# A blocked triangular inverse: half-width products, a transpose in place of the third product, and masks multiplied at the eviction

## What was changed

- Y is formed from `bm` itself, and only for the right-hand block of each pair of blocks, so 64 of 128 columns. VectorE multiplies it by the mask (`above`) while it takes it out of PSUM. GpSimd's mask product remains for the first step alone, and ScalarE no longer copies Y.
- X' Y also has 64 columns, and VectorE subtracts it from the right-hand blocks of Z alone.
- Y' X is gone. From level 2 on Z is transposed on TensorE behind the Y product of the next level, and ScalarE copies the left-hand blocks into X.
- The constants become one 128 x 128 mask and a 128 x 5 x 4 x 64 array.

```diff
@@ -92,7 +92,8 @@
     LO, HI = slice(0, 64), slice(64, P)
     with Stage(nc, "delta") as st:
         lim = st.sb("lim", [P, 4, P])
-        level = st.sb("level", [P, 6, P])
+        level = st.sb("level", [P, P])
+        above = st.sb("above", [P, 5, H, P // 2])
         norm_w = st.sb("norm_w", [P, P])
         gc = st.sb("gc", [P, 36])
         ex = st.sb("ex", [P, 3, 36])
@@ -119,7 +120,7 @@
...
+        Y = several("Y", 2, (P, H, P // 2))
         zt = several("zt", 2)
         o = several("o", 2)
...
         def heads_of(b, r=slice(0, P)):
             return b[r, :].rearrange("p (h n) -> p h n", h=H)
 
+        def blocks_at(ap, l, odd):
+            return ap.rearrange("p (j e n) -> p j e n", e=2, n=1 << l)[:, :, odd, :]
+
+        def joined(ap, l):
+            return ap.rearrange("p (j n) -> p j n", n=1 << l)
+
+        def near(b):
+            return b[:, 0:2 * P]
+
+        def hf(h):
+            return slice(h * P // 2, (h + 1) * P // 2)
+
+        LEFT, RIGHT = 0, 1
+
         with nc.Block() as block:
 
             @block.sync
             def _(sp):
                 sp.dma_start(lim[:, :, :], io["gm_lim"]).then_inc(const_here, 16)
-                sp.dma_start(level[:, :, :], io["gm_level"]).then_inc(level_here, 16)
+                sp.dma_start(level[:, :], io["gm_level"]).then_inc(level_here, 16)
+                sp.dma_start(above[:, :, :, :], io["gm_above"]).then_inc(level_here, 16)
                 sp.dma_start(norm_w[:, :], io["gdn_norm_w"].partition_broadcast(P)).then_inc(norm_here, 16)
                 sp.dma_start(bsel[:, :], io["bsel"]).then_inc(bsel_here, 16)
                 for h in range(H):
@@ -329,7 +345,7 @@
 
                 def first(t):
                     s = slot(t)
-                    pe.wait_ge(tm_ready[s], z_at(t, 0))
+                    pe.wait_ge(tm_ready[s], nth(t) + 1)
                     if nth(t):
                         pe.wait_ge(w_ready[s], nth(t))
                     for h in range(H):
@@ -339,35 +355,39 @@
                 def y_product(t, l):
                     s = slot(t)
                     pe.wait_ge(z_ready[s], z_at(t, l - 1))
+                    if l == 6:
+                        for h in range(H):
+                            mm = pe.matmul(a_bank[s][LO, h * P + 64:(h + 1) * P], bm_of(t)[HI, h, LO], Z[s][HI, h, HI], start=True, stop=True)
+                        mm.then_inc(y_done[s], 1)
+                        for h in range(H):
+                            mm = pe.transpose(z_bank[s][LO, h * P:h * P + 64], Z[s][LO, h, LO], ident[LO, LO])
+                        mm.then_inc(x_done[s], 1)
+                        return
+                    for h in range(H):
+                        mm = pe.matmul(near(a_bank[s])[:, hf(h)], bm_of(t)[:, h, :], blocks_at(Z[s][:, h, :], l, RIGHT), start=True, stop=True)
+                    mm.then_inc(y_done[s], 1)
+                    if l > 1:
+                        for h in range(H):
+                            mm = pe.transpose(z_bank[s][:, hd(h)], Z[s][:, h, :], ident[:, :])
+                        mm.then_inc(x_done[s], 1)
+
+                def zx_products(t, l):
+                    s = slot(t)
+                    pe.wait_ge(y_ready[s], e_at(t, l))
                     if l == 1:
                         pe.wait_ge(x0_ready[s], nth(t) + 1)
                     else:
                         pe.wait_ge(x_ready[s], x_at(t, l - 1))
-                    if l == 6:
-                        for h in range(H):
-                            mm = pe.matmul(a_bank[s][LO, h * P + 64:(h + 1) * P], bm_of(t)[HI, h, LO], Z[s][HI, h, HI], start=True, stop=True)
-                        mm.then_inc(y_done[s], 1)
-                        return
-                    pe.wait_ge(tm_ready[s], z_at(t, l))
-                    per_head(a_bank[s], lambda h: tm[s][:, h, :], lambda h: Z[s][:, h, :]).then_inc(y_done[s], 1)
-
-                def zx_products(t, l):
-                    s = slot(t)
-                    pe.wait_ge(y_ready[s], e_at(t, l))
                     if l == 1 and nth(t):
                         pe.wait_ge(u_ready[s], nth(t))
                     if l == 6:
                         for h in range(H):
-                            mm = pe.matmul(z_bank[s][LO, h * P + 64:(h + 1) * P], X[s][LO, h, LO], Y[s][LO, h, HI], start=True, stop=True)
+                            mm = pe.matmul(z_bank[s][LO, h * P + 64:(h + 1) * P], X[s][LO, h, LO], Y[s][LO, h, :], start=True, stop=True)
                         mm.then_inc(z_done[s], 1)
                         return
-                    per_head(z_bank[s], lambda h: X[s][:, h, :], lambda h: Y[s][:, h, :]).then_inc(z_done[s], 1)
-                    if l == 5:
-                        for h in range(H):
-                            mm = pe.matmul(a_bank[s][LO, h * P:h * P + 64], Y[s][LO, h, LO], X[s][LO, h, LO], start=True, stop=True)
-                        mm.then_inc(x_done[s], 1)
-                    elif l < last_level(t):
-                        per_head(a_bank[s], lambda h: Y[s][:, h, :], lambda h: X[s][:, h, :]).then_inc(x_done[s], 1)
+                    for h in range(H):
+                        mm = pe.matmul(near(z_bank[s])[:, hf(h)], X[s][:, h, :], Y[s][:, h, :], start=True, stop=True)
+                    mm.then_inc(z_done[s], 1)
 
                 def solve(t):
                     s = slot(t)
@@ -555,13 +575,18 @@
                     act.activation(flat(bm_of(t)), flat(bm_of(t)), ACT.Exp, scale=-1.0)
                     act.activation(flat(dec_of(t)), flat(dec_of(t)), ACT.Exp).then_inc(dec_ready, 1)
 
-                def take_y(t, l):
+                def take_corner(t):
                     s = slot(t)
-                    act.wait_ge(y_done[s], y_at(t, l))
-                    if l == 6:
-                        act.activation(Y[s][LO, :, HI], heads_of(a_bank[s], LO)[:, :, HI], ACT.Copy).then_inc(y_ready[s], 1)
+                    act.wait_ge(y_done[s], y_at(t, 6))
+                    act.activation(Y[s][LO, :, :], heads_of(a_bank[s], LO)[:, :, HI], ACT.Copy).then_inc(y_ready[s], 1)
+
+                def take_x(t, l):
+                    s = slot(t)
+                    act.wait_ge(x_done[s], x_at(t, l))
+                    if l == 5:
+                        act.activation(X[s][LO, :, 0:32], heads_of(z_bank[s], LO)[:, :, 0:32], ACT.Copy).then_inc(x_ready[s], 1)
                     else:
-                        act.activation(flat(Y[s]), a_bank[s][:, :], ACT.Copy).then_inc(y_ready[s], 1)
+                        act.activation(blocks_at(flat(X[s]), l, LEFT), blocks_at(z_bank[s][:, :], l, LEFT), ACT.Copy).then_inc(x_ready[s], 1)
 
                 def fill_corner(t):
                     s = slot(t)
@@ -588,17 +613,20 @@
                 decays(8)
                 rows_exp(0)
                 decays(0)
-                take_y(8, 1)
                 rows_exp(1)
                 decays(1)
-                take_y(8, 2)
+                take_x(8, 1)
                 take_solved(8)
                 for p in range(PAIRS):
                     a, b, c, d = range(2 * p, 2 * p + 4)
                     more = p < PAIRS - 1
                     for l in range(1, N):
-                        take_y(a, l)
-                        take_y(b, l)
+                        if l > 1:
+                            take_x(a, l - 1)
+                            take_x(b, l - 1)
+                        if l == 6:
+                            take_corner(a)
+                            take_corner(b)
                         if l == 1:
                             if p:
                                 squares(a - 2)
@@ -635,22 +663,17 @@
             @block.gpsimd
             def _(pool):
 
-                def part(t, l):
+                def part(t):
                     s = slot(t)
-                    if l == 0:
-                        wait_turn(pool, bm_ready, nth_front(t) + 1, pool_turns)
-                        if nth(t):
-                            q = 8 if t == 1 else t - 2
-                            wait_turn(pool, y_done[s], y_at(q, 2 if q == 8 else 5), pool_turns)
-                    else:
-                        wait_turn(pool, y_done[s], y_at(t, l - 1), pool_turns)
-                        if l == 1:
-                            wait_turn(pool, x0_ready[s], nth(t) + 1, pool_turns)
-                    pool.tensor_tensor(tm[s][:, :, :], bm_of(t)[:, :, :], head(level[:, l, :]), ALU.mult).then_inc(tm_ready[s], 1)
+                    wait_turn(pool, bm_ready, nth_front(t) + 1, pool_turns)
+                    if nth(t):
+                        q = 8 if t == 1 else t - 2
+                        wait_turn(pool, y_done[s], y_at(q, 0), pool_turns)
+                    pool.tensor_tensor(tm[s][:, :, :], bm_of(t)[:, :, :], head(level[:, :]), ALU.mult).then_inc(tm_ready[s], 1)
 
                 def first_inverse(t):
                     s = slot(t)
-                    wait_turn(pool, tm_ready[s], z_at(t, 0), pool_turns)
```

(48 more changed lines are left out.)

## The program it belongs to

```python
a_mat = jnp.where(strict, jnp.einsum('bnhid,bnhjd->bnhij', kb, kc) * decay, 0.0)
rhs = jnp.concatenate([vc * bc[..., None], kb * jnp.exp(gc)[..., None]], axis=-1)
sol = lax.linalg.triangular_solve(jnp.eye(C) + a_mat, rhs, left_side=True,
                                  lower=True, unit_diagonal=True)
u, w = sol[..., :dv], sol[..., dv:]
```

## Baseline

| | us |
|---|---|
| median of 3 runs | 2749.58 (2747.6 to 2757.18) |
| the profiled execution | 2755.34, span 2753.6 |
| PE busy | 2534.8 (92%) |
| PEld busy (weight loads, overlapping PE) | 1843.3 (67%) |
| DVE busy | 1457.9 (53%) |
| POOL busy | 793.1 (29%) |
| ACT busy | 692.0 (25%) |

### One profiled run, no edit

One profiled execution on the slowest core, in us unless ns is written; L12 is line 12 of the kernel. 1 busy time (PEld: TensorE's weight loads), 2 busy tenths in 40 slices (PEclk: granted clock), 3 DMA queues, 4 the chain that ended last, 5 costly groups with the idle time before them and its releaser, 6 DMA issues. The chain is left out here.

```text
span 2753.6 us, 37277 instructions
## 1 busy us (share of the span) xinstructions
PE 2534.8 (92%) x14028; PEld 1843.3 (67%) x14028; DVE 1457.9 (53%) x2690; ACT 692.0 (25%) x1306; POOL 793.1 (29%) x655
## 2 busy tenths in 40 slices
PE   8999996999798889588869997899999999999999
PEld 5555554899644444255548775687888888888887
DVE  4565644566256655133434533357877877871132
ACT  2434421232245556333321102212100000000000
POOL 0101101355133444343407312034323323311530
PEclk9999998899899999799989998999999999999999
DMA  6011013211521002777734303232111111122345
GB/s 221 26 50 51 26 50 122 77 45 55 158 75 56 23 21 66 239 266 253 246 138 157 127 16 122 92 115 68 46 46 33 45 46 38 40 84 101 145 152 91
DMA packets 205092, 263.59 MB, mean 96 GB/s; under 512 B 58673, under 2 KB 134962, under 8 KB 204530
## 3 DMA queue, kind: packets, MB, share of 16 engines
q1 hardware_dynamic: 181730, 188.33, 21.6%
q0 software_dynamic: 16928, 60.96, 6.2%
q10 hardware_dynamic: 6256, 11.93, 1.4%
HBM read 227.55 MB, written 37.81 MB: 96 GB/s over the span
## 5 line engine op out<-in xcount | busy, mean ns | idle before, releaser
L3495 PE MATMUL tr_bank<-ahead_turned,ahead_main 128*128 128x272 f32 x1056 | 249.3, 392 | 1.4 <-issue 1.4
L3556 PE MATMUL tr_bank<-tr_early,ahead_turned 128*128 128x272 f32 x1056 | 242.3, 392 | 0.0
L3495 PEld LDWEIGHTS tr_bank<-ahead_turned,ahead_main 128*128 128x128 f32 x1056 | 200.6, 190 | 43.0 <-issue 1.8
L3556 PEld LDWEIGHTS tr_bank<-tr_early,ahead_turned 128*128 128x128 f32 x1056 | 200.6, 190 | 41.4
L1105 PE MATMUL front_wide<-front_w_nat,front_x 128*128 128x512 f32 (+1 forms) x576 | 224.2, 546 | 0.0
L1105 PEld LDWEIGHTS front_wide<-front_w_nat,front_x 128*128 128x128 f32 x576 | 109.4, 190 | 107.5 <-issue 95.7
L3246 POOL TENSOR_TENSOR tr_early<-tr_early,tr_small 128x1088 f32<-128x1088 f32 x22 | 54.7, 2488 | 382.0 <-DVEq L4015 382.0
L1874 POOL TENSOR_SCALAR pa_s_win<-pa_s_win,pa_sums 128x640 f32<-128x640 f32 (+4 forms) x64 | 104.5, 1648 | 175.9 <-DVEq L1991 175.9
L1091 PE MATMUL front_acc<-front_x,front_w_c 128*128 128x364 f32 (+1 forms) x480 | 150.1, 472 | 0.0
L1091 PEld LDWEIGHTS front_acc<-front_x,front_w_c 128*128 128x128 f32 x480 | 92.3, 192 | 56.8 <-issue 3.1
L2516 PE MATMUL ns_cc<-ahead_turned,ns_wab 64*64 64x256 f32 x2048 | 120.3, 394 | 3.3 <-issue 3.0
(11 more groups left out here) (599 smaller groups left out, 5043.5 us busy)
## 6 DMA issues: line engine op xcount, KB each, us to landing
ahead_main<-in_cache_kv SPq DMA_DIRECT2D x136, 256.0 KB, 4.2
ahead_turned<-in_w_down SPq DMA_DIRECT2D x40, 704.0 KB, 4.3
ahead_main<-in_w_up SPq DMA_DIRECT2D x44, 512.0 KB, 4.7
ahead_main<-in_cache_kv POOLq DMA_DIRECT2D x80, 256.0 KB, 4.7
ns_last<-in_cache_kv POOLq DMA_DIRECT2D x40, 256.0 KB, 4.8
ahead_main<-in_cache_memT POOLq DMA_DIRECT2D x2, 4096.0 KB
tr_early<-in_cache_memV POOLq DMA_DIRECT2D x2, 4096.0 KB
front_w_c<-in_w_chan SPq DMA_DIRECT2D x12, 512.0 KB, 3.5
```

Of the source, the lines that this page charges most:

```text
L3495: mm = pe.matmul(out[:, h, :], w[:, k, :], b[:, k, cols], start=(k == 0), stop=(k == KD // 2 - 1))
L3556: mm = pe.matmul(out[:, h, :], w[:, f_, :], b[:, f_, cols], start=(f_ == 0), stop=(f_ == FH - 1))
```

## A guess before measuring

The prediction took TensorE, busy throughout at full clock, to bound the stage. Savings of 15 + 2 + 3 us less 12 us of stalls gave 8 us saved and 2741 us, 8 in 10 between 2724 and 2756.

## Timing with the edit

The kernel now needs 0.54% more time.

The changed kernel took 2767.05 us (median of 10 runs, 2761.34 to 2783.05) against 2752.72 us for the kernel before (10 runs): a ratio of 1.0054, 95% interval 1.0037 to 1.0070. It is slower by about 15 us, above the range of the prediction (2724 to 2756 us) and on the other side of its forecast.

The account below looks back on a forecast made before the run.

Parts of the forecast that it names:

- The transpose in place of the third product: Per tile and level on TensorE, X's update becomes a transpose: 33 swaps save 15 us, level 5 about 2 us more.
- Half columns: TensorE's products with half the moving columns: priced at almost nothing; if columns did count, 82 products would save up to 36 us more.
- The start: At the start of the stage, TensorE's 5.46 us wait for GpSimd's mask product mostly goes, saving 3 us.
- The mask multiply in VectorE's queue: VectorE's masking multiply waits behind its side work, delaying the second product in each of three pairs: 12 us of new stalls.
- the sum: Whole kernel: 15 + 2 + 3 - 12 = 8 us saved.
- the case that ended at 2756 us: Strongest other way: the new stalls reach 25 us and pull TensorE's granted clock down; no chance of its own given.

## Afterwards

### Why the prediction was wrong

The main cause: products of 64 columns, together with TensorE's new waits for VectorE's mask multiply, left TensorE at 1.2 GHz for up to 50 us at a time. From 530 to 645 us the granted clock was 0.70 where it had been 1.00, 34 us of full clock. With 128 columns put back and all else of the change kept, the clock there was 1.00 again and the kernel ran at 0.9953 of the time before instead of 1.0054: 28 us of difference (24 us between the medians, which were measured against two sets of runs of the kernel before). With the masks given back to GpSimd and the 64 columns kept it ran at 0.9918. Each of the two alone costs little; the pair costs what the change had gained and more.

Ratio to the kernel before, all with the transpose:

| | masks by GpSimd | masks by VectorE |
|---|---|---|
| 128 columns | 0.9923 | 0.9953 |
| 64 columns | 0.9918 | 1.0054 (the change) |

Added one by one, the transpose (-0.0077), the mask move (+0.0030) and the half columns (-0.0005) would give 0.9948. The change measured 1.0054, so the pair costs another 0.0106, about 29 us.

- *The transpose in place of the third product saves 17 us.* Right in kind, somewhat small: alone it saved 21 us (ratio 0.9923, interval 0.9904 to 0.9943), and the store that ends the stage went out 21.9 us earlier.
- *Half columns save almost nothing.* Right at full clock, wrong as a price in this kernel. A product over four heads advances TensorE by 0.84 us with 64 columns and by 0.89 us with 128, so the 84 narrow products (the prediction counted 82) save about 4 us at full clock. The records follow each other every 0.105 us with 64 columns and every 0.11 us with 128, while the whole 128 x 128 weights are loaded each time. The Trainium skill says under "TensorE: Matmul & The Clock Gate", section "Back-to-back issue gap", that the spacing of such pairs is set by weight load and matmul together; these rows agree.
- *The start gains 3 us, since TensorE's wait for GpSimd's mask product mostly goes.* Wrong. That wait of 5.46 us became one of 1.81 us for VectorE, and the first product began 2.9 us earlier. But a new wait of 1.11 us for the masked Y followed, the products from there to 486 us ran at 1.2 GHz, and in the sample tile's second level TensorE waited 2.65 us for VectorE's mask multiply, where it had waited 2.62 us for ScalarE's copy of Y. The second product of that level began at 490.40 us against 490.60 us: a gain of 0.2 us. The products of 16 columns behind it began at 498.05 us against 496.78 us, so by then the changed kernel was 1.3 us late; from 494 to 496 us its clock was 0.50 against 0.96.
- *The mask multiply in VectorE's queue, behind the argument blocks and the sample's work, costs 12 us of waits.* About right: with 128 columns the mask move cost 8 us (0.9923 to 0.9953), and TensorE's waits for Y after 495 us came to 10.0 us there and 9.5 us in the changed kernel. They stand where they were forecast: in the changed kernel 1.11 and 2.24 us in the first pair (the second with the sample's work), 1.17 and 1.13 us in each of the next two, and one of 1.51 us at the head of the second pair that was not forecast.
- *The step that failed* is the sum: every duration in it was taken at full clock, and the clock was let fall only in the case that ended at 2756 us, with 25 us of waits. 9.5 us of waits were enough, because of the very term that was priced at almost nothing, the half columns. In its place the runs showed a cost of about 29 us for narrow products and waits together. Narrow products take TensorE almost as long as wide ones, so they looked free; their price was the clock.

The trace of the kernel before held a warning. There the sample's products of 16 columns run between 497 and 510 us, TensorE is busy throughout, and the clock falls all the same. The first 32 of them took 3.64 us, the next 32, of the same form, 6.85 us (timeline, then 10 us stretches of TensorE):

```profile
503.19 6.85 PE L420 MATMUL delta_w<-delta_wq,keys_room 128*128 128x16 f32 x32
...
496.00:506.00 10.00, 10.00 (x71) 0.75 0.01 2
506.00:516.00 10.00, 10.00 (x53) 0.57 0.00 0
516.00:526.00 10.00, 10.00 (x92) 1.00 0.01 2
```

It rose again in the products of 128 columns that followed. The prediction read the first group for the pitch of a narrow product and did not look at the clock behind it.

The Trainium skill ("TensorE: Matmul & The Clock Gate", section "What's actually happening") says that the clock is passed at half or full rate by how busy TensorE has been. The two levels are what the rows show. By that rule, 30 us at 0.50 with 10.00 of 10 us busy in the profile (546 to 576 us of the changed kernel) would not be expected; the busy share that the profile shows does not tell which level is granted here, and the measurement decides.

What stays open is which property of the products the clock follows. The runs show falls, or a clock that stays down, with 64 and with 16 columns behind full weight loads. But from 562 to 579 us of the changed kernel it stayed down through products with 64 x 64 weights, with 64 rows and 512 columns, and single groups of 128 columns, and these were not separated from one another. No run has the narrow products and VectorE's masks without the transpose, so the transpose's own part in the loss is not shown either.

### What to carry to other kernels

A product that was cut to half its columns but kept its weights took 0.84 us of TensorE instead of 0.89 us here, and with it the clock was lost; read the granted clock of the stretch where such products already run before pricing more of them. The same wait of 2.24 us was followed by up to 4 us of low clock with 128 columns and by about 50 us with 64, so changes that thin TensorE's products and changes that add waits to its chain should be tried apart before they are put together. Here the transpose with the masks left on GpSimd gave 0.992 of the time, with or without the half columns.

### What the runs showed of the hardware

- With 64-column products, and the corner's and the sample's products behind them, TensorE stayed at 1.2 GHz for about 50 us while the profile showed it busy 10.00 of 10 us; with 128-column products behind the same 2.24 us wait it was back at 2.4 GHz within 4 us.
- Waits of 1.00 us (sample's work moved) and 1.25 us (masks by GpSimd) were followed by a fall, but not every such wait with narrow products is: in the changed kernel those of 1.51, 1.13 and 2.24 us after 520 us were, those of 1.11, 1.17, 1.17 and 1.13 us were not. In the kernel with 128 columns a wait of 0.91 us was not either:

```profile
545.16 2.05 PE L389 MATMUL delta_z<-delta_Y,delta_X 128*128 128x128 f32 x16 [0.91 <-DVE delta_Y L797]
```

- Of the 21.7 us by which the stage ended later, 6.6 us were made up again further on; of the 21.9 us gained with the transpose alone, the span kept 20.6 us (one profiled execution of each kernel).
